# Hybrid RWKV-7 and RG-LRU layer: ScalarE's last token scalings moved to VectorE, with a re-measured plan

## Chip, cores and metric

One Trainium2 chip, all 8 cores. The program is the same on each core; the time is that of the slowest core, in microseconds of the device. Engines are named TensorE (PE), VectorE (DVE), ScalarE (ACT), GpSimd (POOL) and SyncE (SP).

## Reference

One inference step of one layer, float32 inputs, D = 2048, 4 prompts of 2048 tokens and 128 single new tokens ("samples"). What is computed:

```python
h = rmsnorm(x, norm_g)            # x * rsqrt(mean(x*x) + 1e-6) * g
z = h @ w_in                      # 2048 -> 10368
# token shift: zs = z_sh + mu * (z_prev - z_sh), split in r, k, v and two LoRA inputs
# branch 1, RWKV-7, 16 heads of 64, per token:
S = S * d_t + (S @ a_t) b_t^T + v_t k_t^T
y = S r_t                         # then group norm, bonus, silu gate, @ w_out_rwkv
# branch 2, RG-LRU: conv of 4, gates by block matmuls, then
h_t = a_t * h_{t-1} + sqrt(1 - a_t^2) * (i_t * x_t)   # silu gate, @ w_out_lru
merged = sigmoid(m_r) * y_r + sigmoid(m_g) * y_g
out = rmsnorm(x + merged @ w_out) # and the new states of both branches
```

## The kernel before, in words

Each core takes half of one prompt, 1024 own tokens (`xown`), and also runs the state part of the first 1024 tokens of its prompt (`xprev`), so that no core waits for another. A flag multiplies the carried state by 0 or 1. Both token sets are cut in two parts of 512, so there are four parts p = 0 to 3; part 3 has 16 sample tokens with it. The heads go in pairs hp = 0 to 7. A unit is one part and one pair; units 0 to 15 alternate between p = 0 and 1 and compute only what the state needs, units 16 to 31 alternate between p = 2 and 3 and compute outputs too (`FULL`). `unit(n)` gives p and hp.

A part is staged once. For each of its four tiles of 128 tokens, step `("x", p, t)`: SyncE loads the tile, ScalarE sums its squares (line 1336, Square with an accumulator), and makes the inverse root by Ln and Exp (lines 1339 and 1342); then the tile is scaled into bf16 `xn`. For p below 2 VectorE scales it (line 1664), for p = 2 and 3 and the sample tile ScalarE does (line 1345, Identity with a scale). Then come 16 steps `("xt", p, k)`, in which TensorE transposes (line 1011) and VectorE copies out with the norm's gain. The tiles of parts 0 and 1 are loaded into four buffers of `hTB`, those of parts 2 and 3 all into one, `XT0`; so each load waits until the tile before has been scaled (semaphore `xn`).

Every projection is taken in four quarters of four contraction blocks each (line 1053). The RWKV chunk work is made of many 64x64 matmuls, evicted by ScalarE (lines 1452, 1455, 1459) and VectorE. ScalarE's functions need tables, marked "E" (Ln and Exp) and "S" (sigmoid); a change of table is a load of its own.

The order of the instructions on each engine is not written by hand. `planned()` runs when the kernel is built. `worklist()` lists every step with the engine that it needs, its duration and what must have ended. `LANES` gives each kind of step a first and last place, in units, relative to its own unit; `xs` holds the places at which parts 2 and 3 are staged, and part 1 is staged at the first value of `z0`. The planner then advances in time: whenever an engine is free it takes, among the ready steps whose place is at most `AHEAD` beyond the frontmost waiting step, the one of lowest rank:

```python
rank = x.place + SWITCH * (x.table is not None and x.table != loaded)
if e == "P":
    rank += STAY * (tiling(x.step) != shape)
if x.place > front + AHEAD or best and best[0] <= rank:
    continue
```

`SWITCH` holds back a step that needs another table, `STAY` one that needs another tile shape of TensorE than the last ("w", whole 128x128 tiles, or quarter tiles), `TURN` is the modelled time of such a change. Only the resulting order and the PSUM banks go into the program; at run time the engines wait for each other by semaphores. Where the planner sees TensorE idle it inserts fillers (line 997), matmuls on constants that nothing reads. Behind the 32 units follow a fence, the gates and branch outputs (`mz`, `my`, lines 1265 and 1275) and the output projection (`fo`, line 1306) in a fixed order.

Of the kernel before, what the change touches and what calls it, by code (L numbers as in the profile page):

```python
# [41 lines left out]
class Plan:  # L42
# [93 lines left out]


def lane(steps, name, n):


# [376 lines left out]
def build():  # L517
# [201 lines left out]
    def num(*st):  # L719
        return plan.num[st]  # L720
# [882 lines left out]
    def program_dve():  # L1603
# [36 lines left out]
        for st in plan.order["D"]:  # L1640
# [211 lines left out]
            elif k == "sb":  # L1852
# [10 lines left out]
                if i5 == 4:  # L1863
                    dve.wait_ge(s("sw2"), hp + 1)
# [240 lines left out]
```

## Time and profile before

| what | value |
|---|---|
| median of 3 runs (lowest to highest) | 1718.2 us (1715.28 to 1721.08) |
| profiled execution, its own time | 1716.33 us |
| its span on the slowest core | 1715.3 us |
| spans of the 8 cores | 1702.9 to 1715.3 us |
| granted TensorE clock, mean by core | 0.986 to 0.991 of full |
| TensorE busy | 94% of the span |
| VectorE busy | 64% |
| ScalarE busy | 61% |
| GpSimd busy | 5% |

The span is counted from the first to the last instruction on the core; the device time is 1.0 us above it. Busy shares are means over stages with different limits, so they name no bound by themselves. A busy TensorE includes the fillers.

### The profile page before, as it was taken

The page shows a single profiled execution, that of the slowest core. Times are in us where ns is not written, and L with a number is a line of the kernel's source. Part 1 is how long each engine was busy: PE and PEld are TensorE (multiplying, and loading weights), DVE is VectorE, ACT ScalarE, POOL GpSimd, SP SyncE. Part 2 cuts the span into 40 slices and gives each one's busy share as a digit, 9 for nine tenths or more (in the row PEclk, how much of TensorE's full clock was granted, in tenths as well). Part 3 has the DMA queues.
Part 4 walks back from the last instruction along what each step waited for, and adds up shares of the span by engine and source line. Part 5 has one row for each costly group of instructions (what it writes and reads, how often), then busy time and mean ns, then how long its engine had stood idle before and what let it go on. Part 6 is the DMA issues. An engine that isn't in the chain of part 4 may idle for free.

```text
span 1715.3 us, 60494 instructions; the slowest of 8 cores (1702.9 to 1715.3 us)
## 1 busy us (share of the span) xinstructions
PE 1619.9 (94%) x23071; PEld 997.2 (58%) x23071; DVE 1105.3 (64%) x2349; ACT 1053.2 (61%) x1918; POOL 89.5 (5%) x173
## 2 busy tenths in 40 slices
PE   6898899889999999999999999999899999999997
PEld 3454555555556666666666666666566666666443
DVE  4656786677677779898989898988732222222433
ACT  4589789988888777777777777786621111111222
POOL 2000000000000000000000000000011111100000
PEclk9899999999999999999999999999999999999999
DMA  9632221220121232414242424243366655543442
GB/s 251 96 74 77 39 40 39 79 39 15 27 40 27 40 64 46 89 46 90 49 90 50 91 47 95 41 94 64 80 99 102 105 100 100 100 75 53 171 155 101
DMA packets 73921, 132.16 MB, mean 77 GB/s; under 512 B 42917, under 2 KB 43150, under 8 KB 70366
## 3 DMA queue, kind: packets, MB, share of 16 engines
q0 software_dynamic: 24512, 72.91, 25.8%
q1 hardware_dynamic: 49134, 55.39, 10.6%
q8 instruction: 197, 3.23, 0.8%
q14 instruction: 78, 0.64, 0.1%
HBM read 187.59 MB, written 13.67 MB: 117 GB/s over the span
## 4 chain that ended last, share of the span: by engine, by line
PE 79%; issue 7%; ACT 7%; DVE 6%; DMA 1%; DVEq 0%; ACTq 0%; SPq 0%
PE pb L1053 26%; PE pb L1265 12%; PE pb L1275 6%; PE pb L1306 6%; PE pb L977 4%; PE pb L1135 3%; PE pb L1154 2%; PE pb L1115 2%; PE pb L1141 2%; PE pb L1095 1%; PE pb L1173 1%; PE pb L1203 1%; PE pb L1011 1%; DVE s_ARENA L1930 1%; PE pb L997 1%
## 5 line engine op out<-in xcount | busy, mean ns | idle before, releaser
L1053 PE MATMUL pb<-s_hTB,s_WB 128*128 128x264 bf16 (+1 forms) x2304 | 391.6, 312 | 5.0 <-issue 1.8
L1053 PEld LDWEIGHTS pb<-s_hTB,s_WB 128*128 128x128 bf16 x2304 | 202.9, 98 | 109.8 <-issue 22.5
L1581 ACT ACTIVATE s_ARENA<-pb 128x347 f32<-128x347 f32 (+1 forms) x90 | 41.3, 459 | 284.0 <-PE pb L1265 284.0
L1265 PE MATMUL pb<-s_hTB,s_WB 128*128 128x347 bf16 (+1 forms) x1440 | 214.8, 311 | 0.4 <-DVEq L1649 0.4
L1988 DVE TENSOR_TENSOR s_ARENA<-pb,s_ARENA 128x347 f32<-128x347 f32 (+1 forms) x96 | 49.8, 519 | 245.7 <-PE pb L1275 244.7
L1053 PE MATMUL pb<-s_HA,s_WB 128*128 128x512 bf16 x768 | 201.1, 391 | 0.1
L1265 PEld LDWEIGHTS pb<-s_hTB,s_WB 128*128 128x128 bf16 x1440 | 140.7, 98 | 71.5 <-issue 0.9
L1452 ACT CAST s_ARENA<-pb 128x512 bf16<-128x512 f32 x192 | 108.3, 584 | 40.2 <-PE pb L1136 39.2
L774 POOL DMA_DIRECT2D s_WB<-w_in x106 | 56.2, 530 | 1357.1 <-PE pb L1053 1101.2
L1275 PE MATMUL pb<-s_HA,s_ARENA 128*128 128x347 bf16 (+1 forms) x768 | 115.7, 311 | 0.0
L1135 PEld LDWEIGHTS pb<-s_ARENA 64*64 64x64 bf16 x1536 | 74.7, 106 | 66.1 <-issue 64.1
L1135 PE MATMUL pb<-s_ARENA 64*64 64x128 bf16 x1536 | 98.1, 223 | 13.3 <-ACT s_ARENA L1459 6.5
L1459 ACT CAST s_ARENA<-pb 128x512 bf16<-128x512 f32 x160 | 94.0, 587 | 25.2 <-PE pb L1154 24.5
L1053 PEld LDWEIGHTS pb<-s_HA,s_WB 128*128 128x128 bf16 x768 | 63.8, 99 | 66.7 <-issue 9.4
L1275 PEld LDWEIGHTS pb<-s_HA,s_ARENA 128*128 128x128 bf16 x768 | 75.0, 98 | 38.3
L1845 DVE SCALAR_TENSOR_TENSOR s_Hf<-s_Hf,s_DLt,pb 128x64 f32<-128x64 f32 x224 | 61.5, 275 | 50.6 <-PE pb L1210 50.0
L1136 PE MATMUL pb<-s_ARENA,s_ident_b 64*64 64x64 bf16 x1536 | 90.9, 189 | 2.4 <-issue 2.4
L1154 PEld LDWEIGHTS pb<-s_ARENA 64*64 64x64 bf16 x2560 | 55.1, 109 | 49.6 <-issue 47.6
L1369 ACT ACTIVATE s_ARENA<-pb,s_omu 128x512 f32<-128x512 f32 (+1 forms) x109 | 61.9, 595 | 35.6 <-PE pb L1053 18.0
L1306 PE MATMUL pb<-s_ARENA 128*128 128x512 bf16 x352 | 81.2, 378 | 0.0
L1455 ACT CAST s_ARENA<-pb 128x512 bf16<-128x512 f32 x96 | 56.2, 585 | 37.3 <-PE pb L1143 30.5
L1930 DVE SCALAR_TENSOR_TENSOR s_ARENA<-s_ARENA,s_pvec 128x512 f32<-128x512 f32 x96 | 72.1, 751 | 10.4 <-DVE s_ARENA L1925 0.5
(271 smaller groups left out, 3247.0 us busy)
## 6 DMA issues: line engine op xcount, KB each, us to landing
s_WB<-w_in POOLq DMA_DIRECT2D x106, 512.0 KB, 5.4
s_ARENA<-rows SPq DMA_DIRECT2D x80, 128.0 KB, 3.8
s_hTB<-xprev SPq DMA_DIRECT2D x8, 1024.0 KB, 12.9
s_ARENA<-xown SPq DMA_DIRECT2D x8, 1024.0 KB, 5.6
s_hTB<-xown SPq DMA_DIRECT2D x8, 1024.0 KB, 6.0
yp<-s_hTB SPq DMA_DIRECT2D x16, 512.0 KB, 2.7
s_ARENA<-wout POOLq DMA_DIRECT2D x11, 512.0 KB, 6.4
s_ARENA<-swkv SPq DMA_DIRECT2D x8, 512.0 KB, 6.1
```

The source lines that it names most:

```text
L977: pe.matmul(ps(key, i)[:, 0:c.stop - c.start], lhsT=mat[:], rhs=src[:, c], start=True, stop=True).then_inc(fill(key, i), 1)
L1053: i = pe.matmul(ps(key, m)[:, 0:c.stop - c.start], lhsT=wt[:, kc, :], rhs=HT[p // 2][:, kc, first + c.start:first + c.stop], start=(kc == ...
L1135: pe.matmul(o, lhsT=y[r, ch, :], rhs=xin[r, :, ch, :], start=True, stop=False)
L1136: i = pe.matmul(o[:, 1, :], lhsT=ident_b[r, r], rhs=xin[r, 1, ch, :], start=False, stop=True)
L1154: i = pe.matmul(ps(st)[r, ch * 64:(ch + 1) * 64], lhsT=xin[r, 0, ch, :], rhs=y[r, ch, :], start=True, stop=True)
L1265: i = pe.matmul(ps(st, h)[:, 0:c.stop - c.start], lhsT=wt[:, kc, :], rhs=hTB[:, kc, c], start=(kc == 0), stop=(kc == 15))
L1275: i = pe.matmul(ps(st, h)[:, 0:c.stop - c.start], lhsT=wt[:, kc, :], rhs=src[:, kc, c], start=(kc == 0), stop=(kc == 7))
L1306: i = pe.matmul(ps(st, cg)[0:m, 0:512], lhsT=MT[:, j, t * 128:t * 128 + m], rhs=w[:, cg * 512:(cg + 1) * 512], start=(j == 0), stop=(j == 15))
L1369: x = act.activation(out=dst[:, c], in_=ps(key, m)[:, 0:c.stop - c.start], func=AF.Identity, scale=omu[:, blk:blk + 1])
L1452: act.copy(out=o[:, :, g * 4:(g + 1) * 4, :], in_=ps(st)[:].rearrange("p (w a m) -> p w a m", w=2, m=64)).then_inc(empty(st), 1)
L1459: act.copy(out=YL[(st[3] + 1) % 2], in_=ps(st)[:].rearrange("p (a m) -> p a m", m=64)).then_inc(empty(st), 1)
L1930: dve.scalar_tensor_tensor(out=XC[:, 0:PT], in0=XP[:, j:j + PT], scalar=pv(CW0, j * 8 + lb), in1=XC[:, 0:PT], op0=ALU.mult, op1=ALU.add).t ...
```

## The change

The scaling of all tiles, parts 2 and 3 and the samples included, goes to VectorE. ScalarE keeps the squares and the inverse root. The planner's work list says the same (ScalarE's part of such a tile 2.7 us instead of 4.7, VectorE's 1.25). Part 1's staging gets a lane `x1` of its own; it began at the first place of `z0` (-3.09) before, in front of the projections of unit 0. All other places in `LANES`, and `AHEAD`, `SWITCH` and `STAY`, have new values, and a few durations of VectorE steps are changed. Two waits of VectorE on its own earlier steps are added.

```diff
 LANES = {
-    "xs": (0.4532, 12.1526), "z0": (-3.0931, -1.7013), "lora0": (-1.497, -1.7966), "kk0": (-2.6338, -0.9608), ...
+    "x1": (-2.5796, -1.663), "xs": (0.5909, 12.0287), "z0": (-2.7512, -1.1428), "lora0": (-1.416, -1.5756), "kk0":
+    (-1.9214, -0.9104), ...
...
-LOAD, SWITCH = 1.29, 1.085
+LOAD, SWITCH = 1.29, 2.1128
...
             else:
-                op(st, "S", 5, *([(("x", p, t - 1), "A")] if t else [(("x", 1, 3), "D"), (("x", p - 1, 3), "A")]))
-                op(st, "A", 4.7, (st, "S"), (("xt", p, 15) if t == 4 else ("xt", p - 1, 15), "P"), table="E")
+                op(st, "S", 5, (("x", p, t - 1) if t else ("x", p - 1, 3), "D"))
+                op(st, "D", 1.25, (st, "A"))
+                op(st, "A", 2.7, (st, "S"), (("xt", p, 15) if t == 4 else ("xt", p - 1, 15), "P"), table="E")
...
-        op(of("qa"), "D", 0.5, *am1, free)
+        op(of("qa"), "D", 0.34, *am1, free)
...
-            op(of("h", ch), "D", 0.55, (of("h", ch), "P"), (of("b2"), "A"), (of("h0"), "A"))
+            op(of("h", ch), "D", 0.51, (of("h", ch), "P"), (of("b2"), "A"), (of("h0"), "A"))
...
-            op(of("po"), "D", 1.9, (of("pn"), "D"), (of("rs"), "D"), (of("bos"), "D"))
+            op(of("po"), "D", 1.5, (of("pn"), "D"), (of("rs"), "D"), (of("bos"), "D"))
...
-                op(st, "D", (2.35, 1.15, 2.35, 2.35, 2.35)[i], (st, "S"), (of("sb", i - 1), "D"), (("sy", 3, hp - 1), "S"))
+                op(st, "D", (2.35, 1.15, 2.35, 2.35, 2.35)[i], (st, "S"), (of("sb", i - 1), "D"), (("sy", 3, hp - 1), "S"),
+                   *([(("po", 3, hp - 1), "D")] if i == 4 else []))
...
-AHEAD = 1.0369
+AHEAD = 1.1582
 WARM = 0.5
-STAY, TURN = 0.0756, 0.11
+STAY, TURN = 0.0, 0.11
...
-    z0 = LANES["z0"][0]
...
-    rows += [(z0 + i / 32, st) for i, st in enumerate(xstage(1) + [("z24", 1), ("zl", 1)] + [("st", i) for i in range(5)])]
+    x1 = xstage(1) + [("z24", 1), ("zl", 1)] + [("st", i) for i in range(5)]
+    rows += [(LANES["x1"][0] + (LANES["x1"][1] - LANES["x1"][0]) * i / len(x1), st) for i, st in enumerate(x1)]
...
                 act.activation(out=rstd[0:m, c:c + 1], in_=tq1[0:m, c:c + 1], func=AF.Exp, scale=-0.5).then_inc(s("xr"), 1)
-                if p >= 2:
-                    act.wait_ge(s("xr"), xi + 1)
-                    act.activation(out=dst[0:m, :], in_=src[0:m, :], func=AF.Identity,
-                                   scale=rstd[0:m, c:c + 1]).then_inc(s("xn"), 1)
...
-            elif k == "x" and p < 2:
+            elif k == "x":
                 t, xi = st[2], num(*st)
+                m, dst, c = (128, xn[:, t, :], xi % 8) if t < 4 else (NS, xn[:, 0, :], 0)
                 dve.wait_ge(s("xr"), xi + 1)
-                dve.tensor_scalar(out=xn[:, t, :], in0=XT[t], scalar1=rstd[:, xi:xi + 1], scalar2=None,
+                dve.tensor_scalar(out=dst[0:m, :], in0=XT[xload[st][0]][0:m, :], scalar1=rstd[0:m, c:c + 1], scalar2=None,
                                   op0=ALU.mult).then_inc(s("xn"), 1)
...
                 dve.wait_ge(s("km"), n + 1)
+                if n >= 2 and FULL[before(p, hp, 2)[0]]:
+                    dve.wait_ge(*emptied(("rt",) + before(p, hp, 2)))
                 dve.tensor_tensor(out=AR[:, :, 0:64], in0=c3(T2), in1=EPt[:, :, 0:64], op=ALU.mult)
...
                 if i5 == 4:
                     dve.wait_ge(s("sw2"), hp + 1)
+                    if hp:
+                        dve.wait_ge(s("ort"), fu(3, hp - 1) + 1)
```

## Rows read from the trace of the kernel before

**Rows 1.** The page, part 1: busy us (share of the span) xinstructions.

```profile
PE 1619.9 (94%) x23071; PEld 997.2 (58%) x23071; DVE 1105.3 (64%) x2349; ACT 1053.2 (61%) x1918; POOL 89.5 (5%) x173
```

**Rows 2.** Stretches: start:end, length, busy us (instructions) by engine, clock, DMA share, GB/s.

```profile
0.00:86.00 86.00, 65.72 (x448) 34.69 (x449) 46.32 (x102) 42.85 (x64) 12.96 (x28) 0.92 0.82 173
86.00:688.00 602.00, 555.48 (x10589) 331.74 (x10588) 441.12 (x994) 505.64 (x863) 16.36 (x31) 0.98 0.22 46
688.00:1204.00 516.00, 504.29 (x8595) 328.11 (x8592) 448.08 (x957) 401.33 (x754) 20.06 (x38) 1.00 0.35 70
1204.00:1247.00 43.00, 37.66 (x539) 23.93 (x540) 33.01 (x61) 23.72 (x45) 1.06 (x2) 0.96 0.40 82
```

**Rows 3.** The same columns: PE, PEld, DVE, ACT, POOL.

```profile
105.00:165.00 60.00, 52.93 (x1029) 30.47 (x1028) 35.07 (x81) 57.29 (x91) 1.58 (x3) 1.00 0.35 96
165.00:275.00 110.00, 101.26 (x1994) 59.38 (x1995) 85.19 (x188) 89.62 (x154) 3.17 (x6) 0.97 0.19 34
275.00:340.00 65.00, 55.45 (x1032) 31.42 (x1032) 41.41 (x96) 59.80 (x94) 1.58 (x3) 0.97 0.29 77
340.00:450.00 110.00, 101.93 (x1945) 58.82 (x1944) 82.60 (x187) 92.57 (x157) 3.17 (x6) 0.97 0.18 32
```

**Rows 4.** Stretches, instructions of line 997 alone: PE, PEld, clock, DMA.

```profile
105.00:165.00 60.00, 5.17 (x20) 1.63 (x20) 1.00 0.35 96
165.00:275.00 110.00, 1.81 (x6) 0.34 (x6) 0.97 0.19 34
275.00:340.00 65.00, 6.56 (x24) 1.77 (x24) 0.97 0.29 77
340.00:450.00 110.00, 2.42 (x8) 0.45 (x8) 0.97 0.18 32
86.00:688.00 602.00, 20.00 (x72) 5.10 (x72) 0.98 0.22 46
```

**Rows 5.** Timeline of ScalarE: start us, us, engine, line, operation.

```profile
112.30 1.91 ACT L1336 ACTIVATE s_ARENA<-s_ARENA 128x2048 bf16<-128x2048 f32 x1
...
115.08 2.00 ACT L1345 ACTIVATE s_ARENA<-s_ARENA,s_rstd 128x2048 bf16<-128x2048 f32 x1
```

**Rows 6.** Line 1664: ns min/median/max, first and last start; its waits (us, times).

```profile
L1664 DVE TENSOR_SCALAR s_ARENA<-s_hTB,s_rstd x8: 1276/1285/1546, 11.6 to 53.3; 128x2048 bf16<-128x2048 f32 x8
...
  ACT s_rstd L1342: 12.5, 5
```

**Rows 7.** Timeline of VectorE; in brackets the idle time before it.

```profile
22.09 1.55 DVE L1664 TENSOR_SCALAR s_ARENA<-s_hTB,s_rstd 128x2048 bf16<-128x2048 f32 x1
...
53.25 1.28 DVE L1664 TENSOR_SCALAR s_ARENA<-s_hTB,s_rstd 128x2048 bf16<-128x2048 f32 x1 [1.34 <-ACT s_rstd L1342]
```

**Rows 8.** Timeline of GpSimd, issues of small weights.

```profile
21.12 0.72 POOL L798 DMA_DIRECT2D s_GXW<-gxw  x1
...
22.49 1.42 POOL L798 DMA_DIRECT2D s_GXW<-gxw  x1
```

**Rows 9.** The chain of waits: start us, us, what.

```profile
40.48 2.00 ACT s_ARENA L1336 x2
42.54 1.28 ACT L1339
43.84 0.30 ACT s_tq L1339
...
335.96 2.01 ACT s_ARENA L1345
```

**Rows 10.** The chain of waits, two pieces of whole-tile work.

```profile
365.67 0.97 PE pb L1053 x4
...
367.49 1.83 PE pb L1053 x8
```

**Rows 11.** Groups of ScalarE, 86 to 688 us: count, busy us, mean ns, idle before.

```profile
L1385 ACT ACTIVATE s_ARENA<-pb,s_pvec 128x512 f32<-128x512 f32 x38 | 24.1, 689 | 1.8 <-PE pb L1072 1.7
```

More of the change, by code:

```diff
@@ L225, in worklist @@
             else:
-                op(st, "S", 5, *([(("x", p, t - 1), "A")] if t else [(("x", 1, 3), "D"), (("x", p - 1, 3), "A")]))
-                op(st, "A", 4.7, (st, "S"), (("xt", p, 15) if t == 4 else ("xt", p - 1, 15), "P"), table="E")
+                op(st, "S", 5, (("x", p, t - 1) if t else ("x", p - 1, 3), "D"))
+                op(st, "D", 1.25, (st, "A"))
+                op(st, "A", 2.7, (st, "S"), (("xt", p, 15) if t == 4 else ("xt", p - 1, 15), "P"), table="E")
         for k in range(16):
             st = ("xt", p, k)
-            op(st, "P", 0.225, (("x", p, k // 4 if p == 0 else 3), "AD"[p < 2]), banks=[("p", 1, 1, [(st, "D")])])
+            op(st, "P", 0.225, (("x", p, k // 4 if p == 0 else 3), "D"), banks=[("p", 1, 1, [(st, "D")])])
             op(st, "D", 0.4 + 0.2 * (p == 0), (st, "P"))
         if p == 3:
-            op(("xts", 3), "P", 0.4, (("x", 3, 4), "A"), banks=[("p", 1, 1, [(("xts", 3), "D")])])
+            op(("xts", 3), "P", 0.4, (("x", 3, 4), "D"), banks=[("p", 1, 1, [(("xts", 3), "D")])])
             op(("xts", 3), "D", 0.32, (("xts", 3), "P"))
```

47 rows, old and new, of the table LANES are left out of this document.

## Prediction

> **What bounds the kernel now.** I read the page's busy shares first. TensorE is busy 1619.9 us of 1715.3, 94%, ScalarE 61% [rows 1]. That says "TensorE", but an average over stages hides which stage has room, so next come the stretches of the span [rows 2]. TensorE stands idle 20.3 us in the first 86 us, 46.5 us (602 less 555.5) between 86 and 688, where the units of the two halves of the previous tokens run, 11.7 us between 688 and 1204, where those of the own tokens run, and 5.3 us up to 1247. Behind that the gates and the output projection follow in an order that the diff leaves alone. Between 86 and 688 ScalarE is busy 505.6 of 602 us, 84%, VectorE 73%; between 688 and 1204 ScalarE is down to 78% and TensorE at 98%. So there is room in one place, and the engine nearest to its limit there is ScalarE.
>
> Third, that place cut at the moments at which the own tokens are staged (normalised and transposed, tiles ("x", 2, t) and ("x", 3, t)) [rows 3], with the filler matmuls of line 997 in the same stretches [rows 4], because a filler stands where the planner found nothing to do and counts as busy. With staging: 105 to 165 has 7.1 us idle and 5.2 of filler, 12.2 of 60 (20%); 275 to 340 has 9.6 and 6.6, 16.1 of 65 (25%). ScalarE is busy 95% and 92% there. Without: 165 to 275 has 8.7 and 1.8, 340 to 450 has 8.1 and 2.4, 10.5 of 110 each (9.5%), at 81% and 84% of ScalarE. At that 9.5% the first window would lose 5.7 us and the second 6.2, so staging costs 6.5 and 9.9 us more. This is the measure of how much of ScalarE's staging work reaches TensorE, and the prediction stands on it.
>
> **The change, part by part.** *The scaling moves.* One tile takes on ScalarE a Square of 1.91 us from 112.30 on, three short instructions, and the Identity of line 1345, 2.00 us, up to 117.08 [rows 5]: 4.8 us, 19.1 for four tiles. The Identity, 8.0 us of each window, goes; that of the ninth tile, the samples, I cost at the same 2.0, since it is as long in its free dimension. What share comes back as time? By the measure above 6.5 / 19.1 = 0.34 in the first window and 9.9 / 19.1 = 0.52 in the second: 2.7 + 4.2 = 6.9 us, and 0.34 x 2.0 = 0.7 for the sample tile. The bounds are nothing (the excess belongs to something else in staging) and all 18.0 us.
>
> VectorE takes over nine scalings. It does the same operation, same size and types, on the previous tokens: 1.285 us [rows 6], so 11.6 us in all. Its cover is VectorE's idle time, 24.9 us of the first window and 23.6 of the second [rows 3], and I cost it at nothing; without cover it is 1.28 us a tile. The instruction also waits at the head of VectorE's queue for the inverse root from ScalarE, and behind it stand the PSUM evictions and the steps of the state recurrence for which TensorE waits. On the previous tokens these waits were 12.5 us in five [rows 6], the shortest 1.34 [rows 7], but with little else to do. The next tile's load waits for the scaling as before, now 1.28 us of it, not 2.00, and nothing but further loads stands behind it on SyncE's queue in this stretch.
>
> GpSimd issues every weight block. The same small issue took 0.72 us alone and 1.42 us [rows 8] while VectorE scaled a tile from 22.09 us on, itself 1.55 us long there [rows 7]. So eight scalings may each hold a weight issue by 0.7 us, 5.6 in all; no wait of TensorE for a weight is on the chain here, so I take nothing. The Trainium skill ("GPSIMD Engine Reference", section 8, Key points) says that GpSimd shares its SBUF interfaces with VectorE and meets contention from instructions in a 2-port mode, which speaks against this change; the trace agrees with the rule, and by it the sum would be up to 5.6 us worse if weights were late.
>
> *The place of the first tokens' second half.* In the start the chain of waits runs serially through ScalarE: Square at 40.48, a table load at 42.54 [rows 9], and so on to VectorE's last scaling at 53.25 [rows 7], with TensorE waiting. The new lane puts this stage at -2.58 to -1.66, behind the first projections of unit 0. The planner takes only steps within AHEAD of the frontmost one. By hand: with the front at -3.09 and AHEAD 1.04 the limit was -2.05, which let six of the eight quarters of unit 0 go ahead; at -2.58 and 1.16 it is -1.42, which lets a seventh go (at -1.44). A quarter of four matmuls takes 0.97 us with its turn [rows 10], so up to 1 us is won. The same limit now also lets the LoRA step at -1.50 between the tiles, and its sigmoid wants another table: a load of 1.28 us [rows 9], 1.27 us for the pair of evictions (24.1 us in 38) [rows 11], and a load back of 1.28, 3.8 us on the serial chain. I take +1.0, bounds -1.0 and +3.8.
>
> *SWITCH from 1.085 to 2.11.* It is added to the place of a step that needs another table. Every candidate lies within AHEAD of the front, and both values exceed their AHEAD, so such a step already lost to any that needs none. Nothing changes by this; zero. Should table loads fall through the new places all the same, each is 1.28 us of ScalarE at some 0.43 of pass-through (the mean of 0.34 and 0.52), 0.6 us. The load at 42.54 ends at 43.82 and the function starts at 43.84, with nothing between [rows 9]. The Trainium skill ("ScalarE: Activation LUTs", What ACT_TABLE_LOAD costs) puts a switch at 1283 ns plus a drain of 1380; the load agrees, the drain does not show here, and with it a load saved would be worth about twice as much.
>
> *STAY from 0.0756 to 0.* The planner no longer prefers the tile shape that TensorE is in. A piece of four matmuls of 512 columns takes 0.97 us, one of eight 1.83 [rows 10]: four more cost 0.86, so each piece has 0.11 us of its own. How many ties now fall the other way the trace can't show. Bounds: none, and sixty more pieces, 6.6 us; I take fourteen, +1.5.
>
> *The lanes and durations.* All places are new. Between 86 and 688, idle and filler together are 66.5 us [rows 2, 4], 50 without the staging excess. The two windows without staging lose the same 9.5% under different parts of the plan, which argues for a floor set by dependences, so I take 4% of the 50, -2.0. Bounds -6 and +6, the smaller staging excess. Behind 688 there are 17 us of idle (11.7 + 5.3) and TensorE near full: -1.0, bounds -3 and +3.
>
> *The added waits.* One stands ahead of an overwrite of VectorE's own operand, on VectorE's own earlier step, two units back; the other puts the fifth sample step behind the previous pair's output step, also VectorE's. Both are met by order, cost nothing, and at worst show as idle time at lines 1774 and 1867.
>
> **The sum.** -6.9 -0.7 +1.0 +1.5 -2.0 -1.0 = -8.1 us. The profiled execution's own time was 1716.3 us (span 1715.3), so it would become 1708.2; the median of the runs before is 1718.2, 1.9 above it, and 8.1 less is 1710.1. A difference of 0.3%, 5 us, is about what can be told from no change.
>
> **The rivals.** *No change.* The excess in the staging windows could come from the statistics and the transposes, which stay, and the new places could give back what is won. For it: TensorE's busy share is high everywhere. Against it: ScalarE's 95%. Time 1718, chance 0.22.
>
> *More than forecast.* At 92 to 95% ScalarE may be the bound outright; then the whole 18.0 us count, 10.4 more than my 7.6: 1710.1 - 10.4 = 1699.7, about 1700. For it: an Identity stands on the chain at 335.96 [rows 9]. Against it: filler and idle are only 28 us in both windows. Chance 0.16.
>
> *Slower: VectorE's queue.* The scaling waits at its head while TensorE needs evictions. Place: both staging windows; price: eight waits of 1.34 us (the shortest in the start) and eight scalings of 1.28, 21.0 us if all reaches TensorE, less 7.6: +13.4; with the scalings hidden +3.1. The middle, +8, gives 1726. It decides where a scaling and its wait together hold TensorE for 1.6 us a tile: 8 x 1.6 = 12.8 less 7.6 is 5 us. Against it: over a third of VectorE is idle there. Chance 0.17, with the placement at the start as a smaller part.
>
> **How the numbers follow.** Forecast 0.45, the rivals 0.22, 0.16 and 0.17. Forecast alone: 1703 to 1716. Nearly all of forecast and "more" is faster by over 0.3%, except the upper end of the forecast, 0.04: faster 0.57, within 0.3% 0.25 (0.22 and 0.03), slower 0.18. The range leaves out half of "more" and about half of "slower", 1699 to 1725.
>
> **What would show it.** Right: no Identity in the staging windows, nine more scalings of 1.28 us on VectorE; idle plus filler in these windows down by about 3 and 4 us; ScalarE's busy time down by 18 us; about as many table loads between 86 and 688 as before. Wrong: VectorE waiting for the inverse root over 1 us a tile while TensorE waits for evictions; more than 4 us lost before 86; or idle between 688 and 1247 grown past 20 us, which would be the places and not the move.

## The result: slower by half a per cent

The changed kernel takes 1723.4 us (median of 19 runs), the kernel before 1716.8 on the same chips; the ratio is 1.0053 (95% interval 1.0038 to 1.0069), some 9 us. In some executions one half of the chip runs at a lower clock; the ratios leave these out, so they are not the quotients of the medians. The forecast was 1710.1, so the sign was wrong; 1723.4 lies at the upper end of the range of 1699 to 1725. The profiled execution of the changed kernel took 1718.4 us, with a span of 1717.3; that is 2.1 us above the profiled execution of the kernel before, and 4.1 in the mean of the eight cores' spans. So the traces show less than half of the 9 us.

The page's first part of the profile after, beside [rows 1]. Of TensorE's matmuls 215 are missing in this record (compare the counts of PE and PEld), so its PE times read low:

```profile
PE 1584.9 (92%) x22820; PEld 994.8 (58%) x23035; DVE 1117.5 (65%) x2358; ACT 1027.7 (60%) x1898; POOL 89.7 (5%) x173
```

ScalarE is 25.5 us less busy (1053.2 to 1027.7), VectorE 12.2 more: the scaling moved as foreseen. The stretches of the changed kernel, in the columns of [rows 2], and then of [rows 3]:

```profile
0.00:86.00 86.00, 57.95 (x347) 30.86 (x353) 40.99 (x91) 36.06 (x56) 11.77 (x26) 0.86 0.81 166
86.00:688.00 602.00, 545.56 (x10661) 337.25 (x10784) 463.09 (x1030) 497.02 (x871) 18.05 (x34) 0.99 0.23 49
688.00:1204.00 516.00, 488.16 (x8415) 324.36 (x8484) 442.75 (x937) 388.44 (x735) 19.61 (x37) 1.00 0.34 69
...
105.00:165.00 60.00, 50.91 (x952) 30.02 (x963) 39.78 (x83) 50.79 (x85) 1.61 (x3) 0.91 0.30 82
165.00:275.00 110.00, 101.26 (x2125) 62.00 (x2148) 89.45 (x202) 94.21 (x162) 3.18 (x6) 1.00 0.20 41
275.00:340.00 65.00, 56.21 (x1113) 33.26 (x1125) 49.87 (x108) 58.13 (x103) 1.59 (x3) 0.97 0.28 77
```

Two things are to be seen. In the first 86 us 353 weight loads of TensorE were done, where [rows 2] have 449: the start fell behind (TensorE's mean granted clock is 0.86 there, in [rows 2] 0.92, behind more idle time; in the window from 105 to 165 it is 0.91, in [rows 3] 1.00). Between 86 and 688 us 10784 were done instead of 10588: there the kernel catches up. (The two orders mix small and large matmuls differently, so the counts are a rough measure.) The scalings themselves, the line's own view (min/median/max ns, and what they waited for):

```profile
L1663 DVE TENSOR_SCALAR s_ARENA<-s_ARENA,s_rstd x9: 1262/1281/1289, 111.7 to 444.8; 128x2048 bf16<-128x2048 f32 x8, 16x2048 bf16<-16x2048 f32 x1
L1663 DVE TENSOR_SCALAR s_ARENA<-s_hTB,s_rstd x8: 1278/1287/1319, 12.2 to 63.2; 128x2048 bf16<-128x2048 f32 x8
...
  ACT s_rstd L1344: 18.1, 8
```

The last scaling of the first tokens' second half starts at 63.2 us; in [rows 7] it was 53.25. What stands ahead of it is on the chain of waits of the changed kernel (start, length, what):

```profile
20.72 24.84 DMA s_lora_w<-wiu
45.56 0.24 issue
45.80 0.71 PE pb L1074 x2
46.51 3.54 PE pb L1055 x8
...
50.72 2.00 ACT s_ARENA L1338 x2
52.72 0.02 issue
52.76 0.03 issue
52.79 1.28 ACT L1341
54.09 0.30 ACT s_tq L1341
```

TensorE's order now has the LoRA step of unit 0 (a small matmul with weights of its own, and a sigmoid on ScalarE) between the quarters of its first projection, and ScalarE's has the sigmoid ahead of all four tiles of the second half. The step's weights, two blocks of 128 KB, are issued by GpSimd at about 20 us among 17 other transfers issued between 15 and 50 us, and the later one lands 24.8 us after its issue. Until then the step holds TensorE's queue and ScalarE's at once. TensorE and ScalarE in the timeline of the changed kernel, with the idle time before each group in brackets:

```profile
35.96 1.28 ACT L1373 ACT_TABLE_LOAD   x1 [1.14 <-DVE s_ARENA L1729]
...
45.80 0.71 PE L1074 MATMUL pb<-s_LW,s_lora_w 64*128 64x512 bf16 x2 [8.96 <-DMA s_lora_w<-wiu]
...
46.48 1.27 ACT L1383 ACTIVATE s_ARENA<-pb,s_pvec 128x512 f32<-128x512 f32 x2 [7.97 <-PE pb L1074]
```

In the kernel before the second block took as long to land, but this step ran at 61.8 us and waited for nothing (the landing, then TensorE's timeline):

```profile
s_lora_w<-wiu POOLq DMA_DIRECT2D x1, 128.0 KB, 25.3
...
61.75 0.39 PE L1072 MATMUL pb<-s_LW,s_lora_w 64*128 64x512 bf16 x2
```

The clock of TensorE fell during this idle time: up to 41 us it was granted in full, between 42 and 51 us at 0.50, the lower of its two levels (1.2 and 2.4 GHz), and the pair of LoRA matmuls took 0.71 us where it took 0.39 before.
The first Square of the second half starts 10.2 us later than in [rows 9], 50.72 instead of 40.48.

To see where the kernels gain and lose later, I take the last step of the state recurrence of each of the 32 units (16 of the previous tokens, 16 of the own), the mean of the 8 cores of the profiled execution, and its difference to the kernel before, in us:

```
                  unit 0    15     16     31
changed kernel     +8.4   -9.3   +0.1   +5.1
```

So three parts: the start loses 10 us, the units of the previous tokens win it back by unit 16, those of the own tokens lose 5 again. The parts are rough, since a step's time also moves with its place in a new order: unit 15 ends 9.3 us earlier and unit 16, the next, 0.1 later. Kernels with the same order compare cleanly. This table goes on with the experiments.

### The profile page after: what moved, and what is told of

Read it like the earlier page. It is cut to its first block, busy times and chain, and to the rows that moved or that the text cites. A ratio compares the mean times of both kernels' runs of the same rounds, so it can differ in the third digit from the quotient of the medians.

```text
span 1717.3 us, 60203 instructions; the slowest of 8 cores (1707.6 to 1717.3 us)
## 1 busy us (share of the span) xinstructions
PE 1584.9 (92%) x22820; PEld 994.8 (58%) x23035; DVE 1117.5 (65%) x2358; ACT 1027.7 (60%) x1898; POOL 89.7 (5%) x173
## 3 DMA queue, kind: packets, MB, share of 16 engines
q0 software_dynamic: 24512, 72.91, 25.5%
q1 hardware_dynamic: 49134, 55.39, 10.7%
## 4 chain that ended last, share of the span: by engine, by line
PE 73%; issue 8%; DVE 8%; ACT 5%; DMA 5%; DVEq 0%; SPq 0%; ACTq 0%; POOL 0%; POOLq 0%
PE pb L1055 23%; PE pb L1267 12%; PE pb L1277 6%; PE pb L1308 6%; PE pb L1137 3%; PE pb L979 3%; PE pb L1156 3%; PE pb L1143 2%; PE pb L1117 2%; DMA s_lora_w<-wiu 1%; PE pb L1097 1%; PE pb L1205 1%; DMA s_ARENA<-rows 1%; DMA s_ARENA<-xown 1%; PE pb L1175 1%
## 5 line engine op out<-in xcount | busy, mean ns | idle before, releaser
L1055 PE MATMUL pb<-s_hTB,s_WB 128*128 128x264 bf16 (+1 forms) x2205 | 367.4, 308 | 17.9 <-issue 14.2
L1055 PE MATMUL pb<-s_HA,s_WB 128*128 128x512 bf16 x681 | 183.5, 393 | 14.0 <-issue 11.1
L776 POOL DMA_DIRECT2D s_WB<-w_in x106 | 57.1, 539 | 1359.9 <-PE pb L1055 1097.3
L1156 PE MATMUL pb<-s_ARENA 64*64 64x64 bf16 x2560 | 72.4, 195 | 10.0 <-issue 7.8
```

Of the source, the lines that this page charges most:

```text
L776: pool.dma_start(out=wslot(k)[:].rearrange("p a b -> p (a b)"), in_=where).then_inc(s("wb%d" % (k % NW)), 16)
L1055: i = pe.matmul(ps(key, m)[:, 0:c.stop - c.start], lhsT=wt[:, kc, :], rhs=HT[p // 2][:, kc, first + c.start:first + c.stop], start=(kc == ...
L1156: i = pe.matmul(ps(st)[r, ch * 64:(ch + 1) * 64], lhsT=xin[r, 0, ch, :], rhs=y[r, ch, :], start=True, stop=True)
```

## The experiments

Every kernel here computes the whole result. "Re-planned" means that the planner made a new order from changed input; "order kept" that the order and the PSUM banks of a kernel were taken over and only the named steps moved. The ratios are to the kernel before, on the same chip.

### The start

**Unit 0's LoRA step behind the second half's statistics**: one dependence more in the changed kernel, re-planned.

```
- op(st, "P", ..., (("zl", p), "A"), banks=...)
+ op(st, "P", ..., (("zl", p), "A"), *([(("x", 1, 3), "A")] if n == 0 else []), banks=...)
```

> The changed kernel, but in the planner's work list unit 0's LoRA step waits for the last tile of part 1 on ScalarE, so it is ordered behind the staging and no longer stands in front of it. Theory 1 (the loss is at the start: the LoRA step stands ahead of the staging of part 1 and waits there for its weights until about 46 us): the last scaling of part 1 comes at 53 to 54 us and not at 63, TensorE's first transposes of part 1 near 55, and the ratio to the kernel before falls from 1.005 to 0.997 to 1.000, about 9 us less than the changed kernel. Theory 2 (the start's delay is absorbed later and the new places behind 86 us cost the time): the staging ends at 53 all the same, but the ratio stays at 1.003 to 1.006.

Measured: 1.0005 (0.9984 to 1.0026), 8 us below the changed kernel. The scaling of the second half ends at 54.0 us (mean of the cores; before 53.7, changed kernel 64.4). The plan was made anew, and 46 of 1951 steps of TensorE stand elsewhere.

**The LoRA weights issued early**: the two issues go from behind the first weight blocks to right behind the first one; the order is that of the changed kernel, step for step.

```
  load(0)
+ pool.dma_start(out=lora_w[0:64, :], in_=wdu_d[:, :]).then_inc(s("ld_lw"), 16)
+ pool.dma_start(out=lora_w[64:128, :], in_=wiu_d[:, :]).then_inc(s("ld_lw2"), 16)
  pool.wait_ge(s("ld_x2"), 16)
```

> The changed kernel with its order unchanged, but the two LoRA weight loads are issued right behind the first weight block, before the second and third. Theory 1, in the form that the wait is for the data and not for the table loads: TensorE's LoRA matmuls start at 36 to 40 us and not 45.8, the staging of part 1 ends at 55 to 58 us, ratio 0.999 to 1.002. If instead the step's own work on ScalarE (the table loads and two evictions) is the loss, little changes: ratio 1.004 to 1.006. Theory 2 also says 1.003 to 1.006.

Measured: 0.9980 (0.9966 to 0.9994), 12.5 us below the changed kernel (1.0053 less 0.9980, by 1717; with both intervals, 9 to 16). The scaling of the second half ends at 56.5 us, 7.9 earlier, and the last unit 7.6 earlier, so the traces carry the gain of the start to the end but show 8 us of the 12.5. This is the cleaner of the two tests: no engine's steps are reordered, only GpSimd's issues. The timeline of this kernel at the same step, TensorE and ScalarE:

```profile
40.02 0.61 PE L1074 MATMUL pb<-s_LW,s_lora_w 64*128 64x512 bf16 x2
...
40.72 1.27 ACT L1383 ACTIVATE s_ARENA<-pb,s_pvec 128x512 f32<-128x512 f32 x2 [2.05 <-PE pb L1074]
...
46.48 5.28 PE L1055 MATMUL pb<-s_HA,s_WB 128*128 128x512 bf16 x12 [3.46 <-DMA s_WB<-w_in]
```

The wait for the LoRA weights is gone. TensorE now waits for blocks of the projection instead, 3.46 us here; two of them are issued behind the LoRA weights now.

**The same early weights in the kernel before**, as a control.

> The kernel before with only the LoRA weights issued early. Its LoRA step stands at 62 us, long after the weights have landed, so nothing waits for them: 0.999 to 1.001. If the early issue were of use by itself (or in the way of the first projection's weights), the ratio would differ from 1 by 0.002 or more.

Measured: 1.0003 (0.9988 to 1.0017). The early issue by itself is worth nothing; it is worth 12.5 us only where the order asks for these weights at 37 us. It isn't free at the start: the projection's blocks land later, and the scaling of the second half ends at 57.1 us where it was 53.7. TensorE's timeline of this control:

```profile
37.65 5.30 PE L1053 MATMUL pb<-s_HA,s_WB 128*128 128x512 bf16 x16 [2.53 <-DMA s_WB<-w_in]
45.78 1.89 PE L1053 MATMUL pb<-s_HA,s_WB 128*128 128x512 bf16 x8 [2.83 <-DMA s_WB<-w_in]
```

These 3.4 us are gone by the last unit (-0.1 us against the kernel before). So the 56.5 of the test above holds the same late blocks, and the old order absorbs a small delay of the start.

**The kernel before with its LoRA step early**: its place is -2.1 instead of -1.497, re-planned; 395 of 1951 steps of TensorE stand elsewhere.

> The kernel before, with one thing moved: unit 0's LoRA step gets the place -2.1, which orders it between the second and third quarter of unit 0's first projection, as in the changed kernel. Theory 1: TensorE waits at it until about 46 us, the staging of part 1 ends 9 to 11 us later than in the kernel before (62 to 64 us), and the ratio is 1.004 to 1.007. Theory 2: the delay is absorbed, ratio 0.999 to 1.002.

Measured: 1.0202 (1.0182 to 1.0222). The scaling of the second half ends at 65.2 us, so the loss of 11 us at the start appears in the old plan too; the other 23 us come later, from an order that changed everywhere. A re-planned kernel doesn't isolate a cause, and the next group shows how little it takes.

### The scaling and the order

**One lane shifted by 0.01** in the kernel before, nothing else.

```
- "xs": (0.4532, 12.1526)
+ "xs": (0.4632, 12.1626)
```

> The kernel before with one lane shifted by a meaningless 0.01 units: xs from (0.4532, 12.1526) to (0.4632, 12.1626). 305 of TensorE's 1951 steps stand elsewhere in the order. Theory of the fitted plan (places were fitted to one set of rates, and any disturbance costs): ratio 1.004 to 1.015, like the move in its re-planned form. If the move itself cost the 17 us there: 0.999 to 1.002.

Measured: 1.0156 (1.0138 to 1.0174). 305 of 1951 steps move, and the time rises by 27 us.

**The move alone, re-planned**: the scalings of the own tokens on VectorE, with every place and duration of the kernel before.

```
- act.activation(out=dst[0:m, :], in_=src[0:m, :], func=AF.Identity, scale=rstd[0:m, c:c + 1])
+ dve.tensor_scalar(out=dst[0:m, :], in0=XT[xload[st][0]][0:m, :], scalar1=rstd[0:m, c:c + 1], ...)
```

> The kernel before with the move alone: VectorE scales the tiles of parts 2 and 3 and the samples, and the work list says so; all places, AHEAD, SWITCH and STAY are those of before. If my pass-through of 0.34 to 0.52 holds: 4 to 8 us faster, ratio 0.995 to 0.998, idle plus filler in the two staging windows down by 3 and 4 us. If the relief of ScalarE is hidden: 0.999 to 1.001. If the scaling at the head of VectorE's queue costs: 1.002 to 1.008, with VectorE waiting over 1 us a tile for the inverse root.

Measured: 1.0100 (1.0081 to 1.0120); 390 steps move.

**The move alone, order kept**: the plan of the kernel before, with the nine scalings put into VectorE's order at the time at which ScalarE did them.

> The kernel before with its order on TensorE, ScalarE, SyncE and its banks kept step for step; only the nine scalings go from ScalarE to VectorE, put into VectorE's order where ScalarE's statistics end by the planner. This is the move without any re-planning. If my pass-through of 0.34 to 0.52 holds: ratio 0.995 to 0.997 (5 to 8 us less), unit 16 done that much earlier. If the relief is hidden: 0.999 to 1.001. If the move itself is what cost 17 us in the re-planned form: 1.006 to 1.011.

Measured: 1.0032 (1.0017 to 1.0048). The stretches of this kernel, columns as in [rows 2]:

```profile
86.00:688.00 602.00, 557.02 (x10568) 332.24 (x10562) 450.52 (x1001) 489.10 (x853) 16.70 (x31) 0.98 0.22 46
688.00:1204.00 516.00, 504.24 (x8592) 327.93 (x8589) 447.83 (x956) 401.24 (x754) 20.06 (x38) 1.00 0.36 70
```

ScalarE is 16.5 us less busy than in [rows 2] (505.6 to 489.1), and TensorE's work of the same stretch is not further on: 10562 weight loads where [rows 2] have 10588. In the old order the relief is worth nothing, and the kernel loses 5.5 us, of which the traces show 1.5 up to the last unit. VectorE's waits for the inverse root are three of nine here, 1.07, 1.42 and 0.66 us; whether they make the loss isn't shown.

**The move undone, order kept**: the plan of the changed kernel, with the nine scalings back on ScalarE behind their statistics.

> The changed kernel with its order and banks kept step for step, the nine scalings put back on ScalarE behind their statistics. The changed kernel stands at 1.005. If the move is worth 5 to 8 us in this order: ratio 1.008 to 1.010. If the move is worth nothing: 1.004 to 1.006. If the move hurts: under 1.003.

Measured: 1.0144 (1.0117 to 1.0171), 15.6 us above the changed kernel. Its stretch from 86 to 688 us:

```profile
86.00:688.00 602.00, 552.38 (x10531) 327.84 (x10530) 441.32 (x994) 505.44 (x863) 17.41 (x33) 0.98 0.23 47
```

ScalarE is as busy as in [rows 2] again. In this order nearly the whole 18 us of the nine Identities pass through to the end. The same edit is thus worth -15.6 us in one order and +5.5 in the other. Each order was planned with its own placement of the scalings, so each test puts them where the rest of the order doesn't expect them.

### The loss over the own tokens

In the changed kernel's plan some steps of VectorE for the samples (2.35 us each) stand directly ahead of the evictions of the masked products for which TensorE waits.

**These steps behind the evictions**, seven places, order kept otherwise:

```
+ d = plan.order["D"]
+ for i in [i for i in range(len(d) - 1) if d[i][0] == "sb" and d[i + 1][0] == "am"]:
+     sb = d.pop(i)
+     while d[i][0] == "am":
+         i += 1
+     d.insert(i, sb)
```

> The changed kernel; in VectorE's order alone, each sample step that stands directly ahead of mask evictions goes behind them (7 places in the new plan where the old plan has 2). Theory: the second loss, 4 to 5 us between 688 and 1204, is these sample steps: TensorE waits some 1.1 us once per pair at 743, 828, 913, 998 and 1083 and 3.6 us at 1176. Then ratio 0.999 to 1.002 against 1.005 for the changed kernel, and these waits gone. Rival: the loss is spread over the new places; ratio stays 1.004 to 1.006 and the waits reappear elsewhere.

Measured: 1.0044 (1.0028 to 1.0060), within the interval of the changed kernel. The wait at which the edit aimed stands once on each core of the changed kernel, 1.7 to 3.4 us, shortly before its last units; on the slowest core:

```profile
1183.05 0.59 PE L999 MATMUL pb<-s_segmask,s_ident_b 128*128 128x512 bf16 x2 [3.03 <-DVE s_ARENA L1794]
```

It is gone on every core, but waits of 1.24 us for ScalarE stand on seven of them, and the units of the own tokens lose 8.1 us instead of 5.0. The theory fell: these steps don't cost it.

What is left are gaps inside TensorE's work. In the changed kernel one stands in each pair of units, some 86 us apart, always at the end of a row of steps made of 64x64 matmuls alone (output, inverse, masked products). The timeline of the changed kernel:

```profile
742.54 0.41 PE L1156 MATMUL pb<-s_ARENA 64*64 64x64 bf16 x15
744.58 0.21 PE L1156 MATMUL pb<-s_ARENA 64*64 64x64 bf16 x1 [1.63 <-issue]
```

The sixteen matmuls of line 1156 are one step without a wait between them, and the gap stands before the last. On its slowest core the kernel before has no gap over 0.7 us in this stretch; on five others it has one of 0.9 to 1.3 us, near 1190 us, in the same step.

**One projection piece into that row**, in each of six pairs, order kept otherwise:

```
+ o = plan.order["P"]
+ for hp in range(1, 8):
+     st = ("z", 2, hp + 1, 1, 1)
+     if st in o and o.index(st) > o.index(("y", 3, hp - 1)):
+         o.remove(st)
+         o.insert(o.index(("y", 3, hp - 1)) + 1, st)
```

> The changed kernel with one step moved in each of six pairs: in its order TensorE meets, between two pieces of the next unit's projection, an unbroken row of five or six steps made of 64x64 matmuls alone (output of the unit behind, inverse, masks), and a gap of 0.8 to 1.7 us that waits for no semaphore stands at the end of this row in each pair between 700 and 1100 us. Here the projection piece behind the row is put into it, right after the output step; all else keeps its order. Theory A, the row of small matmuls runs TensorE's instruction supply dry: the gaps shrink below 0.4 us each and the time falls by 4 to 6 us against the changed kernel, ratio to the kernel before 1.0020. Theory B, the gaps only show slack that the chain of the recurrence leaves (another wait would stand there): the gaps move or turn into waits and the ratio stays at 1.0053, within 0.001.

Measured: 1.0043 (1.0026 to 1.0059), 1.7 us below the changed kernel, inside both intervals. The timeline of this kernel at the same step:

```profile
747.46 0.28 PE L1162 MATMUL pb<-s_ARENA 64*64 64x64 bf16 x5 [0.26 <-issue]
...
748.77 0.25 PE L1143 MATMUL pb<-s_ARENA 64*64 64x128 bf16 x2 [0.85 <-ACT s_ARENA L1463]
```

The gap without a semaphore shrank to 0.26 us, and a wait of 0.85 us for ScalarE's copies of the inverse stands shortly behind it, once in each of five pairs (0.85, 0.86, 0.91, 0.94 and 1.12 us). So most of the gap seems to be slack that the chain through ScalarE leaves; theory A is wrong in its size of 4 to 6 us. The units of the own tokens don't gain here either: they lose 6.1 us against the kernel before, the changed kernel 5.0.

### Towards a better version

**Early weights, and the second half's statistics right behind the first half's** on ScalarE, the LoRA step behind the second half's transposes.

```
- rows += [(LANES["x1"][0] + ... * i / len(x1), st) for i, st in enumerate(x1)]
+ rows += [(LANES["x1"][0] + ... * i / len(x1) if i > 3 else -8.3 + i / 32, st) for i, st in enumerate(x1)]
```

> A version meant to be better: the changed kernel with LoRA weights issued early, the four tiles of part 1 placed right behind those of part 0 on ScalarE (it stood idle for 12 us there, with the table for Ln and Exp loaded), and unit 0's LoRA step behind the transposes of part 1. If the loads of part 1 have landed by 30 to 42 us: last scaling at 43 to 47 us and not 53 to 56, ratio 0.991 to 0.995. If the loads bound it, or the saving is absorbed: 0.997 to 0.999, like the early weights alone.

Measured: 0.9967 (0.9957 to 0.9978). The scaling of the second half ends at 51.5 us, not at the 43 to 47 expected. The timeline shows what bounds the start then, ScalarE and TensorE:

```profile
46.86 1.91 ACT L1338 ACTIVATE s_ARENA<-s_hTB 128x2048 bf16<-128x2048 f32 x1 [3.00 <-DMA s_hTB<-xprev]
...
52.50 2.72 PE L1013 MATMUL pb<-s_ident_b,s_ARENA 128*128 128x128 bf16 x24 [10.53 <-DVE s_ARENA L1663]
```

The last tile of the tokens lands at 46.8 us, and TensorE is idle for 10.5 us ahead of the transposes.

**The same and the moved sample steps**:

> The best version so far (LoRA weights early, part 1's statistics first, LoRA step late; 0.9967) with the same seven sample steps moved. If the two losses are separate and add: 0.991 to 0.994. If not: 0.996 to 0.998.

Measured: 0.9978 (0.9963 to 0.9993).

**The same, and two projection quarters ahead of the second half's transposes** on TensorE:

> The same as the one before, and two quarters of unit 0's first projection go ahead of the transposes of part 1 on TensorE, which waits there 10 us for the last tile's load. They are 1.9 us of work, so 1 to 2 us less than the one before: 0.990 to 0.993.

Measured: 0.9967 (0.9952 to 0.9982).

**Without the moved sample steps, with the two quarters**:

> Early LoRA weights, the statistics of part 1 right behind part 0, the LoRA step behind the transposes, and two more projection quarters ahead of part 1's transposes on TensorE; the sample steps as in the changed kernel. TensorE stood idle for up to 10 us ahead of these transposes. If the start is still bound by the landing of part 1's loads, nothing is gained, ratio 0.9967 as with the earlier version; if the quarters fill idle time that was lost, 1 to 2 us less, ratio 0.9960.

Measured: 0.9955 (0.9941 to 0.9970).

**And the projection piece of the row of small matmuls**:

> The previous kernel of this call and the moved projection piece of the first. Theory A: 4 to 6 us below the previous one, ratio about 0.9930, and five gaps of about 1 us between 700 and 1100 us are gone. Theory B: the same time as the previous one.

Measured: 0.9934 (0.9913 to 0.9956), 1705.6 us. The moved sample steps are 0.0011 and 0.0012 the slower here (0.9978 against 0.9967, 0.9967 against 0.9955) and 0.0009 the faster in the changed kernel, all within the intervals, so nothing is shown of them. The two quarters bring 0.0011 and 0.0012, within the intervals too. The piece in the row brings 0.0021 here and 0.0010 above, 2 to 4 us, each inside the intervals; over the own tokens' units this kernel gains 2.0 us on its control, where the first one lost 1.1 on its own. This version beats both kernels, the one before by 11 us and the changed one by 20.

The progress of the units for the kernels that carry the argument, as in the table above (the first six rows after the changed kernel's are tests, the last three the better versions):

```
                               unit 0    15     16     31
changed kernel                   +8.4   -9.3   +0.1   +5.1
LoRA step later                  +4.9  -16.4   -5.3   -0.9
LoRA weights early               +0.7  -17.9   -7.9   -2.5
move undone, order kept         +14.5   +6.2  +15.8  +21.7
before, move alone, order kept   +1.1   +2.4   +1.8   +1.5
before, lane shifted by 0.01     -0.8   +9.0  +11.1  +23.8
sample steps moved               +9.1   -9.2   +0.1   +8.2
early weights, statistics early  +1.9  -16.3   -6.7   -2.8
and two quarters                 -2.4  -22.4  -12.5   -7.4
and the piece in the row         -0.9  -21.8  -12.5   -9.4
```

## Why the prediction was wrong

The sum was -8.1 us; +9.1 was measured. Its steps one by one:

**The place of the first tokens' second half: +1.0, bounds -1.0 and +3.8; it costs 10.7 at the start and 8 to 12.5 at the end.** This is the step that failed, and it alone turns the sign: with the LoRA weights early, and no step moved, the kernel is below the one before (0.9980). The prediction saw that the new limit lets the LoRA step in between the tiles and priced what it adds on ScalarE: two table loads and the pair of evictions. That price was too high: the step stands ahead of all four tiles, its sigmoid finds the table loaded at 35.96, and the load at 52.79 is the one of [rows 9], so 1.27 us is all that ScalarE does more. Nor was there 1 us to win: in both plans seven quarters stand ahead of the second half's transposes. What the prediction did not ask for was the third operand. The step needs weights, and their issue stands behind other blocks in GpSimd's queue at a time when the 16 DMA engines are 82% busy [rows 2]. In the old order they took as long, and nothing waited for them. It was a transfer off the path that the new order put on it, and the bound of +3.8 held only costs of execution. My own list of signs named it: "more than 4 us lost before 86".

**The scaling off ScalarE: -6.9 and -0.7, bounds 0 and -18.0.** The upper bound is nearly reached in the new order, 15.6 of the 18.0; in the old order the move costs 5.5, outside the bound of nothing. The value of 0.34 to 0.52 was taken from the idle and filler time of the staging windows [rows 3, 4], and such a share is not a property of the move. In the old order the following steps of all engines are arranged as if ScalarE were busy, so its free time is not used. The new places seem to put work there: with the order kept, 15.6 us are lost as soon as the Identities come back. So I sized the term as if the order stood still, and summed it beside a term for the places, while the two can't be separated.

**SWITCH: zero.** Right. The planner with either value writes the same order, in both kernels. The number of table loads fell by the new places: 6, 47 and 63 of them before in the stretches up to 86, 688 and 1247 us, 5, 46 and 55 after. All loads take 1283 ns still, and the function behind the one at 52.79 starts at 54.09, 0.02 us after its end, as in [rows 9].

**STAY: +1.5 for fourteen more pieces.** The pieces of whole-tile work, without fillers, rose by 21 (259 to 280) up to 688 us and by 3 from there to 1247; at 0.11 each that is 2.6 us, an estimate within the bounds. That they come from STAY and not from the new places isn't shown, nor is their cost: no kernel ran with STAY alone changed.

**The lanes: -2.0 up to 688, bounds -6 and +6.** Without the move the new order is 24.7 us slower than the kernel before (1.0144): 11.8 of it in the start, 4.0 more up to unit 16, 5.9 over the own tokens, the rest behind them. So without the move the places lose 4.0 up to unit 16 where I had -2.0 as a term of its own; but this order was planned with the move, so it isn't a fair test of the places alone. With the move the new order wins 10.6 us between the start and unit 16, where the terms of this stretch add up to -8.1 (-6.9, -0.7, +1.5, -2.0). The number is near, by luck: its parts can't be told apart as I did. Filler and idle time as a measure of what new places can win is not borne out.

**The lanes behind 688: -1.0, bounds -3 and +3.** Wrong, also in its bounds: +5.0 over units 16 to 31, and it stays whether the start is mended (LoRA step later +4.4, LoRA weights early +5.4, early weights and early statistics +3.9) or the move undone (+5.9). In the old order with the move it is -0.3. So it belongs to the new order of the own tokens' units and not to the scaling. That the seven sample steps cost it is excluded. The row of small matmuls isn't shown to: two kernels with the row broken are 1.7 and 3.6 us faster than their controls, both within the intervals, one trace shows a loss of 1.1 us and the other a gain of 2.0, and a wait for ScalarE took the place of the gap. What costs the 5 us stays open.

**The added waits: nothing.** Right: VectorE has no idle time ahead of line 1776 between 688 and 1204 us, and ahead of line 1872, which the first and the fifth sample step share, only 3.2 us, for their load.

**The rivals.** The slower rival named VectorE's queue, and the mechanism is not it: between 86 and 460 us VectorE waited 4.7 us for the inverse root, in three waits of nine, and the staging gains. In the old order, where the move loses 5.5 us, these waits are 3.2 us in three of nine, and its cause stays open. The time of this rival, 1726, comes near the measured one by another cause. "More than forecast" describes the move in the new order. "No change" comes near the relief of ScalarE in the old one, which brings nothing, though that kernel loses 5.5 us.

**The signs.** The Identity is gone and the nine scalings take 1.28 us; ScalarE's busy time fell by 25.5 us instead of 18, the rest by fewer table loads (119 to 108 over the whole span). Idle and filler time of TensorE in the two staging windows fell from 12.2 to 8.4 us and from 16.1 to 7.6 on core 0, the core of [rows 3], by 3.8 and 8.5 where I named 3 and 4. Of the signs of being wrong, the second came: more than 4 us lost before 86.

**GpSimd beside VectorE.** The prediction weighed 5.6 us for weight issues held up by scalings. Two of its readings need care: the issue of 0.72 us at 21.12 was not alone, as VectorE copied transposed tiles out of PSUM from 19.69 to 22.17, and another issue at 26.77 took 1.39 us beside the scaling from 26.86. Nothing of a cost shows: with the order of the changed kernel, the kernel that scales on VectorE is the faster one. The Trainium skill ("GPSIMD Engine Reference", section 8, Key points) says that GpSimd shares its SBUF interfaces with VectorE and contends with its 2-port instructions; the slow issue of 1.42 us in [rows 8] agrees, and no run here shows it in the time.

## What to carry to other kernels

When an order puts a step earlier, list everything that the step needs, and read for each operand when it lands, the small blocks among them: a transfer without a wait in the trace has slack, and that slack is the first thing that an earlier place uses up. In a kernel whose order is fitted, an edit may have no single value: price it with the order kept, in the old order and in the new one, and take neither for the other. Before a re-planned variant is read as an effect, shift something harmless by a hair; here that alone moved the time by 27 us, three times the effect in question.

## What the runs showed of the hardware

Two blocks of 128 KB took 20.2 and 24.8 us from issue to landing in the first 50 us, where the DMA engines are 81% busy over the first 86 us; a block of 512 KB takes 5.7 us in the median over the whole span. Moved ahead of other blocks in the same queue, they took 13.9 and 16.2 us, were there when TensorE came to them at 40.0 us, and the kernel gained 12.5 us. They were also issued 6 us earlier, at 14.3 us. In this stretch the place in the queue and the time of issue tell the landing, and the size hardly does.

The views of the changed kernel, and behind them those of the early weights:

```profile
s_WB<-w_in POOLq DMA_DIRECT2D x5, 512.0 KB, 25.0
...
s_lora_w<-wdu POOLq DMA_DIRECT2D x1, 128.0 KB, 20.2
s_lora_w<-wiu POOLq DMA_DIRECT2D x1, 128.0 KB, 24.8
...
s_GXW<-gxw POOLq DMA_DIRECT2D x2, 64.0 KB, 27.1
...
s_lora_w<-wdu POOLq DMA_DIRECT2D x1, 128.0 KB, 13.9
s_lora_w<-wiu POOLq DMA_DIRECT2D x1, 128.0 KB, 16.2
```

The columns are the tile, the queue, the count, KB each and the median us to landing, for the issues between 15 and 50 us (the last two lines: up to 50 us). In the changed kernel blocks of 64, 128 and 512 KB all take 20 to 27 us.

Within a step of sixteen matmuls that waits for nothing, TensorE stood still for 0.8 to 1.7 us on the slowest core, once in each of five pairs of units, behind a row of more than a hundred small matmuls. With one larger piece put into the row the gap was 0.26 us. What stops it there isn't known from these runs.
